# Rotary halves exchanged by SBUF transfers, and head 0's first projections moved beside the latents

### What is the reference?

```python
def rope(x, positions):              # half-split rotary over the last dim (64)
    ...
    x1, x2 = x[..., :half], x[..., half:]
    return concatenate([x1 * cos - x2 * sin, x2 * cos + x1 * sin], axis=-1)

c_kv   = rms_norm(hn @ w_dkv, kv_latent_norm)      # (S, 256)
k_rope = rope(hn @ w_kr, positions)                # (S, 64), shared by the heads
k_nope, v = c_kv @ w_uk, c_kv @ w_uv               # per head 128 and 128
c_q = rms_norm(h @ w_dq, q_latent_norm)            # (S, 384)
q   = c_q @ w_uq                                   # per head 128 + 64
q_rope = rope(q[..., 128:], positions)
sc = (q_nope . k_nope + q_rope . k_rope) * scale   # block-causal mask, softmax, times v
```

### What does the change do?

The exchange matmuls `qp` and `krj` are gone. For queries, the SyncE queue copies four blocks of 32 partitions of the sine part into a second buffer in SBUF, exchanged, and VectorE adds that buffer to the cosine part. For keys, one transfer brings the upper 64 partitions beside the lower, and VectorE adds the two. The matrices for the exchange are no longer loaded. In the order of steps, head 0's pieces for tile 0 go into `kvq(2)` and for tile 1 into `kvq(3)`; the end of tile 3's latents (norms and scaling) goes among the first 12 blocks of attention, where pieces of tile 1 stood. Elsewhere `qp` now stands behind `vh`, three pieces after its `qx`.

```diff
-    lat = kvq(2, lat)
-    lat = kvq(3, lat)
+    lat = kvq(2, lat, [[("qx", 0, 0)], [("qn", 0, 0)], [("kn", 0, 0)], [("vh", 0, 0)], [], [("qp", 0, 0)]])
+    kvq(3, lat, [[], [("qx", 0, 1)], [("qn", 0, 1)], [("kn", 0, 1), ("sq", q3, 0, 2)],
+                 [("sq", q3, 2, 1), ("sqm", q3, 0, 2), ("vh", 0, 1)], [("qp", 0, 1), ("sq", k3, 0, 2), ("sqm", q3, 2, 1)]])
...
-                some = [("qx", pair, tt)] + some[:2] + [("qp", pair, tt)] + some[2:]
+                some = [("qx", pair, tt)] + some + [("qp", pair, tt)]
...
-    put(("blank", 0))
-    for i, p in enumerate([(kind, 0, 0) for kind in ("qx", "qn", "kn", "vh")]):
-        put(p)
-        fill(lat, i)
-    put(("qp", 0, 0), *lat[4] + lat[5])
-    put(("blank", 1))
-    first = {}
-    for tt, slots in ((1, (0, 0, 2, 1, 4)), (2, (6, 7, 13, 8, 15)), (3, (17, 18, 25, 20, 27))):
+    first = {0: [("sqm", k3, 0, 2), ("fin", q3)], 1: [("krj", 3), ("fin", k3)]}
+    for tt, slots in ((2, (0, 1, 3, 5, 4)), (3, (13, 14, 16, 19, 18))):
...
+    for i, c in ((7, 0), (8, 1), (9, 2)):
+        first.setdefault(i, []).append(("sc", q3, c))
+    first[10] = [("sc", k3, 0)]
+    first[11] = [("sc", k3, 1), ("blank", 1)]
...
-                    q.matmul(bank(st), Jm, RTk, start=True, stop=True).then_inc(*pe_done.up(st))
...
-                    q.matmul(bank(st), swap, qsin(st[2]), start=True, stop=True).then_inc(*pe_done.up(st))
...
-                    q.tensor_tensor(out=qrope(pair, tt * TT, TT), in0=bank(st), in1=qcos(tt), op=ALU.add).then_inc(
+                    q.tensor_tensor(out=qrope(pair, tt * TT, TT), in0=qswapped(tt), in1=qcos(pair, tt),
...
+                elif kind == "kr":
+                    sp.wait_ge(*dve_done.at(("read", st)))
+                    q.dma_start(out=RTk_half, in_=RTk[64:128, :]).then_inc(*kr_half.up(st[1], 16))
+                elif kind == "qx":
...
+                    for lo in (0, 32, 64, 96):
+                        q.dma_start(out=qswapped(tt)[lo:lo + 32, :], in_=qsin(pair, tt)[lo ^ 32:(lo ^ 32) + 32, :]).then_inc(
```

More of the change, by code:

```diff
@@ L132, in put @@
                 if st[2] == 0:
-                    bk.take("mb" if st[1][0] in ("lq", "lk") else "nb", ("norm", st[1]))
-            elif kind in ("unit", "oc", "up", "down", "lat", "kr", "krj"):
+                    bk.take("mb" if st[1][0] in ("lq", "lk") and st[1][1] < 3 else "nb", ("norm", st[1]))
+            elif kind in ("unit", "oc", "up", "down", "lat", "kr"):
                 bk.take("mb", st)
-            elif kind in ("qx", "qn", "kn", "qp", "vh"):
+            elif kind in ("qx", "qn", "kn", "vh"):
                 bk.take(ring["main"], st)
@@ L283, in plan, with kvq @@
     ffn(0, True, opened(("n1", 3)))
-    def kvq(tt, beside):
+    def kvq(tt, beside, own=()):
         for i, c in enumerate((2, 3, 4, 0, 1)):
@@ L289, in kvq @@
             fill(beside, i)
+            fill(own, i)
         put(("kr", tt), ("table", tt))
         fill(beside, 5)
+        fill(own, 5)
         q, k = ("lq", tt), ("lk", tt)
@@ L303, in plan @@
     put(("wa", "uq", 0), ("wa", "qr", 0), ("wa", "uv"), ("wa", "uq", 1), ("wa", "qr", 1))
+    q3, k3 = ("lq", 3), ("lk", 3)
     lat = kvq(1, closing(("n2", 3), 6))
-    lat = kvq(2, lat)
-    lat = kvq(3, lat)
+    lat = kvq(2, lat, [[("qx", 0, 0)], [("qn", 0, 0)], [("kn", 0, 0)], [("vh", 0, 0)], [], [("qp", 0, 0)]])
+    kvq(3, lat, [[], [("qx", 0, 1)], [("qn", 0, 1)], [("kn", 0, 1), ("sq", q3, 0, 2)],
+                 [("sq", q3, 2, 1), ("sqm", q3, 0, 2), ("vh", 0, 1)], [("qp", 0, 1), ("sq", k3, 0, 2), ("sqm", q3, 2, 1)]])
     def head_pieces(hd):
@@ L314, in head_pieces @@
             if pair < NHEAD // 2 and tt // 2 == (hd + 1) % 2:
-                some = [("qx", pair, tt)] + some[:2] + [("qp", pair, tt)] + some[2:]
+                some = [("qx", pair, tt)] + some + [("qp", pair, tt)]
             out += some
         if hd == 1:
-            out.sort(key=lambda p: p[0] in ("qx", "qp"))
+            rest = [p for p in out if p[0] not in ("qx", "qp")]
+            out = rest[:9] + [("qx", 1, 0), rest[9], ("qx", 1, 1), rest[10], ("qp", 1, 0), rest[11], ("qp", 1, 1)]
         if hd + 2 < NHEAD:
@@ L323, in head_pieces @@
         return out
-    def first_pieces(tt):
-        return [(kind, 0, tt) for kind in ("qx", "qn", "kn", "qp", "vh")]
     put(("blank", 0))
-    for i, p in enumerate([(kind, 0, 0) for kind in ("qx", "qn", "kn", "vh")]):
-        put(p)
-        fill(lat, i)
-    put(("qp", 0, 0), *lat[4] + lat[5])
-    put(("blank", 1))
-    first = {}
-    for tt, slots in ((1, (0, 0, 2, 1, 4)), (2, (6, 7, 13, 8, 15)), (3, (17, 18, 25, 20, 27))):
-        for i, p in zip(slots, first_pieces(tt)):
-            first.setdefault(i, []).append(p)
+    first = {0: [("sqm", k3, 0, 2), ("fin", q3)], 1: [("krj", 3), ("fin", k3)]}
+    for tt, slots in ((2, (0, 1, 3, 5, 4)), (3, (13, 14, 16, 19, 18))):
+        for i, kind in zip(slots, ("qx", "qn", "kn", "vh", "qp")):
+            first.setdefault(i, []).append((kind, 0, tt))
+    for i, c in ((7, 0), (8, 1), (9, 2)):
+        first.setdefault(i, []).append(("sc", q3, c))
+    first[10] = [("sc", k3, 0)]
+    first[11] = [("sc", k3, 1), ("blank", 1)]
     first[28] = [("wa", "uq", 2), ("wa", "qr", 2)]
@@ L348, in plan @@
             pieces = head_pieces(hd + 1) if hd + 1 < NHEAD else []
-            start, n_pieces = i if hd else 9, len(pieces)
+            start, n_pieces = i if hd else 12, len(pieces)
             if hd == NHEAD - 1:
@@ L359, in plan @@
             put(*first.get(i, ()))
-        if pieces and (i - start) * n_pieces >= (n_pieces - len(pieces)) * (37 if hd else 28):
+        if pieces and (i - start) * n_pieces >= (n_pieces - len(pieces)) * (37 if hd else 25):
             put(pieces.pop(0))
@@ L402, in build_once @@
     cst_d = dram("cst", [128, C_NCOL], F32)
-    cb_d = dram("cb", [128, 512], F32)
+    cb_d = dram("cb", [128, 128], F32)
     win_d = dram("w_in", [8, 128, 8 * 3 * 128], F32)
@@ L437, in build_once @@
         cst = Mem("cst", 4 * C_NCOL)
-        cb = Mem("cb", 1024)
+        cb = Mem("cb", 256)
         sq = Mem("sq", 4 * K)
@@ L467, in build_once @@
         kr_moved = signal("kr_moved")
+        kr_half = signal("kr_half_moved")
+        swapped = [signal("swapped_%d" % t) for t in range(2)]
         wo_in = [signal("wo_in_%d" % i) for i in range(8)]
@@ L476, in build_once @@
         ones = cb.at(0, 128)
-        Jm = cb.at(256, 128)
-        ident = cb.at(512, 128)
-        swap = cb.at(768, 128)
         def bank(product, lo=0, hi=TT, p0=0, p1=128):
@@ L520, in build_once @@
         RTk = B.at(HSLOT + 10 * K, TT)
+        RTk_half = B.at(HSLOT + 15 * K, TT, BF16, 0, 64)
         def wuq_slot(hd):
@@ L530, in sines, with qcos, qsin, qswapped @@
             return A.at((tt * 8 + 6) * K, TT, F32)
[L532 to L536, removed]
+        def qcos(pair, tt):
+            return A.at((tt * 8 + 4) * K, TT, F32) if pair == 0 and tt < 2 else E.at((10 + 2 * (tt % 2)) * K, TT, F32)
+        def qsin(pair, tt):
+            return As(3, tt) if pair == 0 and tt < 2 else E.at((16 + tt % 2) * K, TT)
+        def qswapped(tt):
+            return W4.at((8 + tt % 2) * K, TT)
         def qrope(pair, lo, n):
@@ L725, in tensor @@
                     ins.then_inc(*pe_done.up(st))
-                elif kind == "krj":
-                    bank_free(st)
-                    pe.wait_ge(*dve_done.at(("read", ("kr", st[1]))))
-                    q.matmul(bank(st), Jm, RTk, start=True, stop=True).then_inc(*pe_done.up(st))
-                elif kind == "qp":
-                    bank_free(st)
-                    pe.wait_ge(*dve_done.at(("read", ("qx",) + st[1:])))
-                    q.matmul(bank(st), swap, qsin(st[2]), start=True, stop=True).then_inc(*pe_done.up(st))
                 elif kind in ("qx", "qn"):
@@ L770, in tensor @@
                     if hd == 0:
-                        pe.wait_ge(*dve_done.at(("read", ("krj", kb // 4))))
+                        pe.wait_ge(*dve_done.at(("krj", kb // 4)))
                     elif hd == 1:
@@ L775, in tensor @@
                     pe.wait_ge(*dve_done.at(("read", ("qn", hd, qt))))
-                    pe.wait_ge(*dve_done.at(("read", ("qp", hd // 2, qt))))
+                    pe.wait_ge(*dve_done.at(("qp", hd // 2, qt)))
                     bank_free(st)
@@ L1070, in vector @@
                 elif kind == "krj":
-                    evict(st, kr(st[1], 64), 64)
+                    dve.wait_ge(*kr_half.at(st[1]))
+                    q.tensor_tensor(out=kr(st[1], 64), in0=RTk[0:64, :], in1=RTk_half, op=ALU.add).then_inc(
+                        *dve_done.up(st))
                 elif kind == "blank":
@@ L1084, in vector @@
                     if pair or tt >= 2:
-                        dve.wait_ge(*dve_done.at(("read", ("qp", pair, tt - 2) if tt >= 2 else ("qp", pair - 1, tt + 2))))
+                        dve.wait_ge(*dve_done.at(("qp", pair, tt - 2) if tt >= 2 else ("qp", pair - 1, tt + 2)))
```

(24 more changed lines are left out.)

### What does the profiler show before the change?

One profiled execution on the slowest core, in us unless ns is written; L12 is line 12 of the kernel. 1 busy time (PEld: TensorE's weight loads), 2 busy tenths in 40 slices (PEclk: granted clock), 3 DMA queues, 4 the chain that ended last, 5 costly groups with the idle time before them and its releaser, 6 DMA issues.

```text
span 1569.6 us, 23546 instructions; the slowest of 8 cores (1566.4 to 1569.6 us)
## 1 busy us (share of the span) xinstructions
PE 1518.1 (97%) x7930; PEld 734.5 (47%) x8088; DVE 1105.7 (70%) x1889; ACT 566.3 (36%) x1019; POOL 95.3 (6%) x135
## 2 busy tenths in 40 slices
PE   5999999999999999999899999999999999999996
PEld 2344444444444444444356666644444444444442
DVE  3887657877778987776666555446877777777776
ACT  3311124322222222255656666744322222222233
POOL 3000000030300000000000000100000000000000
PEclk9999999999999999999999999999999999999998
DMA  9621412331313131202111110431421312131105
GB/s 196 160 41 21 61 41 37 58 75 27 54 27 61 33 50 26 41 0 35 37 19 27 21 23 19 68 55 19 71 33 27 54 22 46 28 54 27 28 1 214
DMA packets 49508, 76.10 MB, mean 48 GB/s; under 512 B 19760, under 2 KB 23600, under 8 KB 48752
## 3 DMA queue, kind: packets, MB, share of 16 engines
q0 software_dynamic: 27936, 53.75, 21.1%
q1 hardware_dynamic: 21456, 20.85, 4.9%
HBM read 107.61 MB, written 8.39 MB: 74 GB/s over the span
## 4 chain that ended last, share of the span: by engine, by line
PE 91%; DVE 4%; DMA 2%; issue 1%; ACT 1%; POOL 1%; DVEq 0%; ACTq 0%; POOLq 0%
PE ps L694 39%; PE ps L709 19%; PE ps L685 7%; PE ps L655 6%; PE ps L780 4%; PE ps L796 4%; PE ps L778 3%; PE ps L724 2%; PE ps L643 2%; PE ps L745 2%; DMA sb_W<-w_in 2%; DVE sb_A L950 1%; PE ps L763 1%; PE ps L753 1%; PE ps L794 0%
## 5 line engine op out<-in xcount | busy, mean ns | idle before, releaser
L694 PE MATMUL ps<-sb_A,sb_W 128*128 128x512 bf16 x2759 | 625.5, 379 | 2.9
L694 PEld LDWEIGHTS ps<-sb_A,sb_W 128*128 128x128 bf16 x2816 | 275.5, 98 | 332.3
L709 PE MATMUL ps<-sb_B,sb_W 128*128 128x512 bf16 x1380 | 327.1, 379 | 1.5
L925 DVE TENSOR_TENSOR sb_h<-ps,sb_h 128x512 f32<-128x512 f32 x384 | 259.7, 688 | 68.1 <-PE ps L685 43.7
L860 ACT ACTIVATE sb_E<-sb_E,sb_cst 128x512 f32<-128x512 f32 x176 | 127.1, 722 | 324.1 <-DVE sb_E L1021 324.0
L709 PEld LDWEIGHTS ps<-sb_B,sb_W 128*128 128x128 bf16 x1408 | 137.8, 98 | 166.1
L853 ACT COPY sb_Dg<-ps 128x512 f32<-128x512 f32 x176 | 103.1, 586 | 271.2 <-PE ps L694 256.2
L1015 DVE TENSOR_SCALAR sb_E<-sb_Dg,sb_cst 128x512 f32<-128x512 f32 x176 | 86.4, 491 | 145.6 <-ACT sb_Dg L853 145.2
L655 PE MATMUL ps<-sb_A,sb_W 128*128 128x512 bf16 x634 | 142.8, 382 | 4.6 <-DVE sb_A L950 2.3
L1021 DVE SCALAR_TENSOR_TENSOR sb_E<-sb_Dg,sb_cst,sb_E 128x512 f32<-128x512 f32 x176 | 132.8, 754 | 18.7 <-DVE sb_E L1018 0.5
L1018 DVE SCALAR_TENSOR_TENSOR sb_E<-sb_Dg,sb_cst,sb_E 128x512 f32<-128x512 f32 x176 | 132.5, 753 | 18.4
(11 more groups left out here) (107 smaller groups left out, 1095.2 us busy)
## 6 DMA issues: line engine op xcount, KB each, us to landing
sb_W<-w_up POOLq DMA_DIRECT2D x44, 512.0 KB, 6.4
sb_W<-w_down POOLq DMA_DIRECT2D x10, 1024.0 KB, 12.0
outT<-sb_h SPq DMA_DIRECT2D x3, 2048.0 KB, 7.4
sb_h<-xT POOLq DMA_DIRECT2D x2, 2048.0 KB, 37.7
sb_W<-w_in POOLq DMA_DIRECT2D x16, 192.0 KB, 19.0
sb_W<-w_in POOLq DMA_DIRECT2D x4, 768.0 KB, 9.0
sb_h<-xT SPq DMA_DIRECT2D x4, 512.0 KB, 11.4
sb_h<-xT POOLq DMA_DIRECT2D x4, 512.0 KB, 24.3
```

What stands on the lines that cost most here:

```text
L694: ins = q.matmul(bank(st), wv[:, k, half, :], As(k, tt), start=(k == 0), stop=(k == 7))
L709: ins = q.matmul(bank(st), dn_slot(gi)[:, j - GROUPS[gi][0], oc * 128:(oc + 1) * 128], ab(j, tt), start=((gi, j) == todo[0]), stop=((gi, j ...
L925: q.tensor_tensor(out=H(oc, tt), in0=bank(product), in1=H(oc, tt), op=ALU.add).then_inc(*dve_done.up(("read", product)))
```

### How fast was the old version?

| what | before |
|---|---|
| time, median of 3 runs | 1572.21 us (1570.74 to 1572.47) |
| span of the profiled execution | 1569.6 us, slowest of 8 cores (1566.4 to 1569.6) |
| TensorE (PE) busy | 1518.1 us, 97% |
| VectorE (DVE) busy | 1105.7 us, 70% |
| ScalarE (ACT) busy | 566.3 us, 36% |
| granted TensorE clock | full speed in nearly all of the span |
| chain that ended last | PE 91%, DVE 4%, DMA 2% |

### What did the forecast say?

The prediction took TensorE to bound the kernel, busy 97% of the span. Removed matmuls (4.3 us) plus recovered idle time (3.7 us) gave 8 us, so 1564.2 us, range 1560 to 1569.5 us.

### What happened to the run time?

Change in run time: -0.35%.

| | before | after |
|---|---|---|
| time, median of 6 runs | 1571.62 us (1570.74 to 1572.47) | 1566.39 us (1564.76 to 1567.92) |
| ratio | | 0.9965, 95% interval 0.9954 to 0.9975 |
| span of the profiled execution | 1569.6 us | 1563.8 us |
| first latent product to first product of the output projection, by core | 316.8 to 317.0 us | 312.0 to 312.2 us on six cores, 311.2 and 311.3 us on two |

The change is faster by 5.2 us (0.35%). The last line of the table is the best ruler here: it spans all that the change touches, it comes from the start times in the trace, and it varies by 0.3 us between the cores of the kernel before, where whole runs spread over 2 to 3 us. It shrank by 4.7 us, from 316.8 to 312.1 us, on most cores.

A forecast was written before the change was run, and what follows sets the result against it.

The forecast's parts named there:

- the 8 us of the sum: Whole kernel: 4.3 us from removed matmuls plus 3.7 us from idle time at the start of attention.
- The work term: TensorE's stream: removing 16 query and 4 key exchange matmuls at 0.216 us each gives 4.3 us.
- the half of the idle time at the start of attention: Start of attention: of about 7 us TensorE idle time, half comes back, about 3.5 to 4 us.
- norms and scaling among the first blocks: First attention blocks: tile 3's two logarithm and exponential chains on ScalarE precede the first softmax blocks, so not all idle returns.
- The waits that it named for the rotary queries: Before the first score: TensorE waits 1.7 us for the sine part and 1.2 us for the sum.
- That the transfers would be hidden: SyncE queue: three pieces, several us, between a query's product and sum, so VectorE's adds wait little.
- the way to the slower side that the prediction named: Transfers behind 4 us transposes hold VectorE's adds, attention banks free late, 16 stalls of about 1 us: 1577 us; slower 0.05.

### Why was the prediction right in direction and too high in size?

The change is faster, as forecast, and 1566.4 us lies inside the forecast range. The gain of 5.2 us is less than the 8 us of the sum, because both terms of the sum were too high.

- **The main cause of the gain is what was said: 20 exchange matmuls left the stream of the engine that bounds the kernel.** Of 5.2 us (1571.6 to 1566.4 us), the stretch from the first latent product to the output projection holds 4.7. With the matmuls put back in the new order it was 314.9 us, against 316.8 before and 312.1 after the change: 2.8 us are the transfers in place of matmuls, and 1.9 us the move of head 0's projections. The split is not exact, as the matmuls put back also take PSUM banks and so shift some waits.
- **The work term was too high.** The prediction took 20 x 0.216 = 4.3 us, and 2.8 us came. On the two cores of eight whose clock does not fall after the change it was 3.7 us. In the heads 1 to 5 ten matmuls went and 1.57 of 2.16 us came back; most of the other 0.6 us is in short holds of TensorE before products with the values, which add up to 0.66 us after the change and to 0.17 us with the matmuls put back. Two of the longest, followed back, ended just after a softmax exponential on ScalarE. At the start of attention another 0.9 us was lost on six cores: TensorE waits there (0.66 and 1.35 us), the granted clock falls to half (1.2 GHz), and three matmuls take 1.49 instead of 0.81 us. The two cores without the fall have a stretch shorter by 0.9 us. The kernel before shows the fall too, on seven of eight cores, but the eighth has the same stretch: there it lay in time in which TensorE waited anyway, 7.4 us of waits on the core without the fall and 5.3 to 5.8 us on the others.
- **The step that failed most is the half of the idle time at the start of attention, 3.7 us, that was to come back.** The move alone brought 1.9 us. The prediction expected norms and scaling among the first blocks to cost something, but took half by feel. The waits that it named for the rotary queries went (1.7 and 1.2 us before the first score). The first was also a wait for a PSUM bank: what waited was a sum of squares for tile 3, which in the plan takes the bank of head 0's first query product, and the exchange stood behind it. Waits of that kind came back. Pieces of head 0 take PSUM banks that ScalarE's logarithm still has to read, 1.0 and 1.1 us, and another 1.35 us is for the first exponential. Giving the sums of squares other banks removed the first two and 1.3 to 1.7 us of the stretch (1564.2 us): they were on the path. Clearing the probability buffers earlier cut the third to 0.35 us and gained nothing (stretch 312.7 us): the next wait, up to 1.82 us, was for the transfer of tile 2's halves, behind SyncE's table step.
- **That the transfers would be hidden was right, and the reason is the move.** VectorE waited for them once, 1.0 us, in 16 adds. With transfers but the old order the kernel took 1586.1 us, 14 us more than before: an exchange takes 4.0 to 5.5 us from sine part to sum, and TensorE waited 13.5 us for three such sums. So the way to the slower side that the prediction named, VectorE held up at the adds, is real, but transposes do not make it; too little other work between a query's product and its sum does. Nor do the transposes take some 4 us each as a rule: in the kernel before, the median from issue to landing is 2.5 us, and four late ones of 13 to 18 us bring the mean to 4.3 us.
- **The two terms do not add.** The prediction summed a gain from the transfers and a gain from the move. Alone, the first costs 14 us and the second brings 2; the transfers pay only together with the move.
- That a whole exchange takes over twice as long as one transfer is the four issues, about 0.6 us each, and SyncE's own waits. One transfer of 32 KB between places in SBUF, issued on SyncE's queue, lands 1.9 us after its issue (row below, from the run with transfers and the old order). The Trainium skill, "DMA: Bandwidth & Descriptors", section "Anatomy of one DMA — SWDGE (gpsimd) path", gives about 2.0 us fixed cost for a transfer on the GpSimd path. The trace's 1.9 us is close to that, though on another path.

```profile
sb_W<-sb_E SPq DMA_DIRECT2D x11, 32.0 KB, 1.9
```

### What carries over to other kernels?

An exchange of partitions by transfers took 4.0 to 5.5 us here from what writes the source to what reads the result. With less other work than that in between, TensorE waited; count the issues on the queue and what the issuing engine waits for before them, not only the landing. When work is moved into a full stretch, look at which PSUM banks it will take and who still reads them. And take an idle stretch apart wait by wait before claiming half of it: most waits here had another close behind them.

### What did the runs show of the hardware that was not expected?

- Four transfers of 32 partitions x 1 KB occupy SyncE's queue for 2.4 us, and the sum that reads the result starts 4.0 to 5.5 us after the source is written, against 0.7 to 1.3 us by a matmul through PSUM in the kernel before.
- A fall of the granted clock to half cost very different amounts: nothing before the change (the core without it has the same stretch, 316.8 us), 0.9 us after it, 1.3 us with the other banks (310.8 against 309.5 us). Before the change the slower work filled time in which TensorE waited anyway.
- VectorE's add became hardly faster when it read the halves from SBUF as bf16 instead of from PSUM as f32: 0.68 us against 0.69 us, the cosine part being f32 in both.
